# Four edits to a one-core decoder layer: the dt projection in column groups, differential tiles turned one head later, a split routing, and row halves in turn

## The chip, the cores and the metric

The kernel runs on one core of a Trainium2 chip. The metric is the device time of one execution in microseconds (us), and lower is better. TensorE (PE in the profile) multiplies and turns matrices, VectorE (DVE), ScalarE (ACT) and GpSimd (POOL) do the rest, and SyncE (SP) issues nearly all loads of weights. All data is float32. A matmul of the source stands in the trace as two records of the same shape, so 8 matmuls are `x16`; a transpose is one record.

## The reference

One layer of a hybrid decoder over 512 tokens of width 1024. A modulated RMSNorm gives `h`, one wide projection of `h` feeds four token mixers (a chunked state space model, dilated attention, differential attention, a gated linear recurrence), and a mixture of experts follows. What the change touches:

```python
(z, xbc, dt_raw, q_b, k_b, v_b, q_c, k_c, v_c, q_d, f_d, i_d, g_d, gate_logits) = jnp.split(h @ w_in, IN_OFFSETS, axis=-1)
xbc = jax.nn.silu(causal_depthwise_conv(xbc, conv_w, conv_b))
dt = jax.nn.softplus(dt_raw.astype(f32) + dt_bias.astype(f32))      # dt_raw: 8 columns of h @ w_in
...
# differential attention, per head and block of 128 queries
attn = pr[:, :, 0] - lam * pr[:, :, 1]
return jnp.einsum("bhqk,bkhe->bqhe", attn, vf)
...
return rms_norm(o, subln_w) * (1.0 - lam_init)
...
# gated linear recurrence, 8 heads with 64 key rows each
attn = jnp.einsum("bhik,bhjk,bhijk->bhij", qi, ki, decay)
...
# routing: sigmoid scores, best group of 8, two experts in it; tokens sorted by expert into blocks
scores = jax.nn.sigmoid((t @ w_router).astype(jnp.float32))
group_score = jnp.sum(lax.top_k(sel.reshape(n_tok, N_EXPERT_GROUPS, EXPERTS_PER_GROUP), 2)[0], axis=-1)
_, idx = lax.top_k(jnp.where(in_group, sel, MASK_VALUE), TOP_K)
wts = wts / jnp.sum(wts, axis=-1, keepdims=True)
```

## The kernel before

Each engine has its own hand-written program, and semaphores tie them. The 512 tokens are four tiles of 128. The order of PE's work is the order of its program. `PROJ` lists the outputs of the input projection; each is 8 matmuls into one of two banks of PSUM, `proj_ps`, and ScalarE drains them in the same order (`drain`). Output o may start when output o-2 is drained. The weights of a unit of four outputs come by one transfer of 2 MB into one of two slots, which SyncE issues once the unit two places before is done.

**dt.** `z`, `xbc_a`, `xbc_b` come first. The third output of `xbc_b` is dt: 32 matmuls with a 128x128 block of `hT` as the stationary side and 8 columns of weights moving (L697). The convolution on VectorE waits for all of it.

**Fills.** Behind it, outputs of later projections stand as fills between the steps of a mixer: `FILL["ssd"]`, `FILL["diff"]`, and from the differential attention on, 32 merges (12 matmuls each, L721 and L726). Fill 14 of `diff` is a sum and one modulation row (`sum9`, `ada10`), fill 15 is `ada11`, `sum10`, `sum11`.

**Differential attention.** 16 steps n = 4 i + h (tile i, head h). PE does the scores of step n+1 (L799), the fill, the transposes of the mixed probabilities (L814), and the products with the values (L818). After head 3 it waits until ScalarE has squared the tile's output (L1173), VectorE has summed it (L1455), ScalarE has taken the root with a load of its table (L1175) and VectorE has scaled it (L1459); then it turns the tile with four transposes (L824), and VectorE stores it (L1461).

**Linear attention.** Eight levels. In each, 8 products q = 2 i + s (tile i, s = lower or upper 64 rows) of four matmuls each go to six banks in turn (L851), all four of one half before the other half. VectorE copies one bank after the other under a mask (L1513, `pick`) and only then is the bank free for the product six places on. Between two levels PE does one merge. VectorE first adds in the merge before (L1469, then a copy L1472 in four of the levels and an addition L1474 in the other four), and then picks.

**Routing.** Tile after tile is normalised (L1621 to L1625), turned (L948) and multiplied with the router (L956). When all four tiles are through, ScalarE takes the sigmoid (L1264) and VectorE chooses (L1648 to L1675, all tiles in one operation where it can be), computes the weights of the pairs (L1677 to L1681), and plans the blocks of experts with PE's help (L981 to L990). L1708 gives SyncE the list of experts by which it loads their weights; L1713 to L1722 make the list of tokens by which GpSimd gathers rows.

Of the kernel before, what the change touches and what calls it, by code (L numbers as in the profile page):

```python
# [16 lines left out]
P = 128  # L17
# [74 lines left out]
def build(nc, x, c, w_ada, b_ada, norm_mix_w, norm_ffn_w, w_in, conv_w, conv_b, ssd_dt_bias, ssd_a_log,  # L92
# [8 lines left out]
    with ExitStack() as ctx:  # L101
# [25 lines left out]
        quarters = sb("quarters", [P, 1])  # L127
        iota_exp = sb("iota_exp", [P, N_EXP])
# [80 lines left out]
        PROJ = [("z", C_Z, 512, 4), ("xbc_a", C_XBC, 512, 4), ("xbc_b", C_XBC + 512, 264, 3),  # L209
# [30 lines left out]
        def outputs(*names):  # L240
# [5 lines left out]
        work = outputs(*(p[0] for p in PROJ[3:N_BEFORE]))  # L246
        FILL = {"ssd": [work[a:b] for a, b in ((0, 4), (4, 6), (6, 8), (8, 11), (11, 13), (13, 15), (15, 18), (18, 20), (20, 21), (21, 23))],
                "diff": [work[a:b] for a, b in ((23, 24), (24, 25), (25, 26), (26, 27), (27, 29), (29, 30), (30, 31), (31, 32),
                                                (32, 33), (33, 35), (35, 36), (36, 37), (37, 38), (38, 39), (39, 41), (41, 44))],
# [87 lines left out]
        for g in range(3):  # L337
            for j in range(DIL_H):
# [64 lines left out]
        hot_ready, ranked, nbc_ready, ends_done, ended_ready, owners_done = (  # L403
            sem("hot_ready"), sem("ranked"), sem("nbc_ready"), sem("ends_done"), sem("ended_ready"), sem("owners_done"))
# [18 lines left out]
                "xbc_b": [xbc_raw[:, 4, 3:3 + T], xbc_raw[:, 5, 3:3 + T], dt_raw],  # L423
# [195 lines left out]
        def _(pe):  # L619
# [58 lines left out]
            def project(name, m):  # L678
# [3 lines left out]
                if name.startswith("sum"):  # L682
# [53 lines left out]
            emit(outputs("z", "xbc_a", "xbc_b"))  # L736
# [65 lines left out]

            df_scores(0)
            for n, (i, h) in enumerate(DF_STEPS):
# [6 lines left out]
                if h == 0 and i:  # L811
# [4 lines left out]
                pe.wait_ge(df_copied, n + 1)  # L816
                for b in range(i + 1):
# [970 lines left out]
```

## Time and profile before

| | us |
|---|---|
| median of 3 runs (1670.19 to 1678.08) | 1671.86 |
| the profiled execution | 1676.51 |
| its span | 1674.8 |
| PE busy in the span | 1464.6 |
| DVE busy | 425.6 |
| ACT busy | 321.2 |

The page gives a mean granted clock of TensorE per slice of the span. By the chain of work that ended last, 73% of the span is PE, 18% transfers and 4% VectorE. The span falls in three parts: up to about 1230 us PE works with few gaps; from there to 1256 us the routing runs; after that the weights of the experts stream in at 424 GB/s.

### The profile page before, as it was taken

To read this page: it belongs to the slowest core of one execution; us is meant where nothing else is said; L and a number is where in the kernel's file an instruction comes from. 1 tells how busy PE (TensorE), PEld (TensorE's weight loads), DVE (VectorE), ACT (ScalarE), POOL (GpSimd) and SP (SyncE) were. 2 spreads that over 40 slices of the span, in tenths; PEclk is the share of its full clock that TensorE was granted. 3 is DMA by queue.
4 is the path that set the end of the run, shared out by engine and by line. 5 is a ranking of instruction groups with operands and counts; after the bars stand their busy time and mean duration, and the time that the engine had idled before them with its cause. 6 is when DMAs were issued, how large, how long until landed. Compare 5 with 4: busy or idle time off the path is not lost.

```text
span 1674.8 us, 14458 instructions
## 1 busy us (share of the span) xinstructions
PE 1464.6 (87%) x5365; PEld 735.2 (44%) x5365; DVE 425.6 (25%) x847; ACT 321.2 (19%) x620; POOL 79.8 (5%) x146
## 2 busy tenths in 40 slices
PE   5999998887899999999999999999956778787872
PEld 2454544433445555545474655545433232232320
DVE  2003335333355664202010033111350101101014
ACT  3013122222263322103011031001111010101011
POOL 2000000000000000000000010000002111111110
PEclk9989999989899999999999999999967999999996
DMA  9013222112312112112121122223009999999974
GB/s 353 26 62 140 101 101 101 50 51 101 123 41 76 39 39 88 51 61 90 51 101 50 47 69 76 88 76 107 26 26 407 424 425 425 424 422 398 404 323 157
DMA packets 91571, 260.20 MB, mean 155 GB/s; under 512 B 10128, under 2 KB 35968, under 8 KB 73856
## 3 DMA queue, kind: packets, MB, share of 16 engines
q1 hardware_dynamic: 83152, 248.82, 38.3%
q0 software_dynamic: 7456, 8.51, 1.5%
q10 hardware_dynamic: 912, 2.16, 0.3%
q8 instruction: 36, 0.59, 0.1%
q14 instruction: 15, 0.12, 0.0%
HBM read 260.98 MB, written 16.30 MB: 166 GB/s over the span
## 4 chain that ended last, share of the span: by engine, by line
PE 73%; DMA 18%; DVE 4%; ACT 2%; issue 1%; SPq 1%; ACTq 0%; DVEq 0%; POOL 0%; POOLq 0%
PE proj_ps L704 19%; DMA w_ring<-in_w_expert_up 15%; PE proj_ps L721 13%; PE proj_ps L701 12%; PE proj_ps L726 7%; PE bank L1022 6%; PE bank L972 3%; PE bank L851 2%; DMA w_ring<-in_w_in 1%; PE bank L897 1%; PE proj_ps L630 1%; PE bank L799 1%; PE bank L818 1%; SPq L496 1%; PE bank L919 1%
## 5 line engine op out<-in xcount | busy, mean ns | idle before, releaser
L704 PE MATMUL proj_ps<-hT,w_ring 128*128 128x512 f32 x736 | 328.2, 606 | 2.5 <-DMA w_ring<-in_w_in 2.5
L721 PE MATMUL proj_ps<-hT,w_ring 128*128 128x512 f32 x512 | 227.9, 598 | 0.9 <-DVE branchT L1601 0.9
L704 PEld LDWEIGHTS proj_ps<-hT,w_ring 128*128 128x128 f32 x736 | 142.2, 195 | 181.2 <-issue 177.6
L701 PE MATMUL proj_ps<-w_ring,hT 128*128 128x512 f32 x448 | 199.6, 605 | 5.9 <-DMA w_ring<-in_w_in 3.6
L721 PEld LDWEIGHTS proj_ps<-hT,w_ring 128*128 128x128 f32 x512 | 96.8, 192 | 117.1 <-issue 114.9
L701 PEld LDWEIGHTS proj_ps<-w_ring,hT 128*128 128x128 f32 x448 | 101.3, 228 | 101.8 <-issue 79.5
L1022 PE MATMUL bank<-w_ring,arena 128*64 128x512 f32 x384 | 93.2, 642 | 25.1 <-DMA w_ring<-in_w_expert_up 23.9
L726 PE MATMUL proj_ps<-branchT,w_ring 128*128 128x512 f32 x256 | 115.1, 592 | 0.0
L1094 ACT ACTIVATE arena<-proj_ps 128x512 f32<-128x512 f32 x70 | 41.5, 593 | 360.6 <-PE proj_ps L704 227.7
L1022 PE MATMUL bank<-hT,arena 128*64 128x512 f32 x176 | 84.5, 636 | 21.2 <-DMA branchT<-in_w_expert_up 21.2
L1022 PE MATMUL bank<-branchT,arena 128*64 128x512 f32 x176 | 84.5, 637 | 0.0
L726 PEld LDWEIGHTS proj_ps<-branchT,w_ring 128*128 128x128 f32 x256 | 48.6, 190 | 61.2 <-issue 61.2
L1022 PEld LDWEIGHTS bank<-w_ring,arena 128*64 128x64 f32 x384 | 29.3, 147 | 88.6 <-issue 86.6
L1729 DVE TENSOR_TENSOR arena<-arena,bank 128x256 f32<-128x256 f32 x23 | 9.7, 421 | 229.4 <-ACT arena L1278 229.4
L1278 ACT ACTIVATE arena<-bank 128x256 f32<-128x256 f32 x23 | 8.8, 383 | 307.7 <-PE bank L1022 307.7
L1090 ACT ACTIVATE arena<-proj_ps 128x512 f32<-128x512 f32 x32 | 19.1, 597 | 234.0 <-PE proj_ps L721 234.0
L1469 DVE TENSOR_TENSOR arena<-arena,proj_ps 128x512 f32<-128x512 f32 x32 | 22.0, 687 | 151.6 <-PE proj_ps L726 151.3
L1735 DVE TENSOR_TENSOR arena<-bank,arena 128x512 f32<-128x512 f32 x46 | 31.8, 691 | 110.9 <-PE bank L1037 110.9
L1022 PEld LDWEIGHTS bank<-hT,arena 128*64 128x64 f32 x176 | 24.8, 146 | 78.6 <-issue 75.4
L1037 PE MATMUL bank<-arena 128*64 128x512 f32 x192 | 43.8, 598 | 15.1 <-ACT arena L1281 14.0
L972 PE MATMUL bank<-w_ring,arena 128*128 128x512 f32 x128 | 55.4, 592 | 0.0
L1037 PE MATMUL bank<-branchT,arena 128*64 128x512 f32 x176 | 40.2, 598 | 13.8 <-ACT arena L1281 11.5
(380 smaller groups left out, 1348.0 us busy)
## 6 DMA issues: line engine op xcount, KB each, us to landing
w_ring<-in_w_in SPq DMA_DIRECT2D x18, 2048.0 KB, 7.4
w_ring<-in_w_expert_gate SPq DMA_DIRECT2D x24, 1024.0 KB, 12.3
w_ring<-in_w_expert_up SPq DMA_DIRECT2D x24, 1024.0 KB, 16.5
arena<-in_w_expert_down SPq DMA_DIRECT2D x24, 1024.0 KB, 18.4
branchT<-in_w_expert_down SPq DMA_DIRECT2D x22, 1024.0 KB, 21.7
w_ring<-in_w_ada SPq DMA_DIRECT2D x10, 2048.0 KB, 8.8
w_ring<-in_w_in SPq DMA_DIRECT2D x16, 1024.0 KB, 4.9
hT<-in_w_expert_gate SPq DMA_DIRECT2D x11, 1024.0 KB, 11.6
```

Source lines behind the costliest of these rows:

```text
L701: mm = pe.matmul(ps[:], tokens_of(hT[:, k, :], TOKEN_MAJOR[name], m), w[:, k, :], start=(k == 0), stop=(k == KD - 1))
L704: mm = pe.matmul(ps[:], w[:, k, P * m:P * m + P], hT[:, k, :], start=(k == 0), stop=(k == KD - 1))
L721: mm = pe.matmul(proj_ps[0][:], g_slot[slot][:, k, c0:c0 + P], hT[:, k, :], start=(k == 0), stop=(k == KD - 1))
L726: mm = pe.matmul(proj_ps[1][:], m_slot[slot][:, k, c0:c0 + P], branchT[:, b * KB + k, :], start=(k == 0), stop=(k == KB - 1))
L851: mm = pe.matmul(bank[q % 6][:, P * n:P * n + P], keys[64 * s:64 * s + 64, n, P * i:P * i + P], queries[64 * s:64 * s + 64, n, P * i:P * i ...
L972: mm = pe.matmul(bank[4 + o % 2][:], merged[:, k, P * i:P * i + P], w_slot[n % 2][:, k, :], start=(k == 0), stop=(k == KD - 1))
L1022: mm = pe.matmul(GU_BANK[s % 2][BLK * a:BLK * a + BLK, :], xgT[s % 2][:, k, BLK * a:BLK * a + BLK], w_wide[2 * (s % 2) + a][:, :, k, :], s ...
L1037: mm = pe.matmul(bank[4 + half][BLK * a:BLK * a + BLK, :], hidT[:, j, BLK * a:BLK * a + BLK], w_down[2 * (s % 2) + a][:, j, 512 * half:512 ...
L1090: act.activation(gate_sb[:, m % 2, :], proj_ps[0][:], ACT.Sigmoid).then_inc(gate_out, 1)
L1094: act.activation(dst, proj_ps[o % 2][:, 0:dst.shape[-1]], ACT.Copy).then_inc(proj_out, 1)
L1469: d(dve.tensor_tensor(gate_sb[:, t % 2, :], gate_sb[:, t % 2, :], proj_ps[1][:], ALU.mult), merge_mul)
L1735: dve.tensor_tensor(yb[s][:, c], bank[4 + half][:], bc_gate2[:, c], ALU.mult).then_inc(y_ready, 1)
```

## The change

- `xbc_b` moves ahead of `xbc_a`, and its third output is made by `dt_rows`: eight matmuls with 32 columns of weights as the stationary side (dt is the last 8 of them), 512 tokens moving, in four column groups. The result is drained to `ada_acc[1]`, and a new output `sum_dt` behind `xbc_a` adds the four groups and turns them with four matmuls against `dt_quarters`. One small reduction on VectorE makes `dt_quarters` at the start.
- In the differential attention a tile's four transposes come after head 0 of the next tile, and its store on VectorE in head 1 (`df_store`). The last tile is turned behind a new fill 16, that takes `ada11`, `sum10`, `sum11` from fill 15, which keeps `ada10`; fill 14 keeps `sum9`.
- In the linear attention the two halves alternate matmul by matmul, into two banks, and both wait for the picks that free both banks.
- Sigmoid and choice run for tiles 0 to 2 first and for tile 3 apart. The counts of the experts come before the ranks on PE (`counted`), the expert list before the list of tokens on VectorE, and the pairs' weights last.

```diff
-        PROJ = [("z", C_Z, 512, 4), ("xbc_a", C_XBC, 512, 4), ("xbc_b", C_XBC + 512, 264, 3),
+        PROJ = [("z", C_Z, 512, 4), ("xbc_b", C_XBC + 512, 264, 3), ("xbc_a", C_XBC, 512, 4), ("sum_dt", 0, 32, 1),
...
+            def dt_rows(ps, w):
+
+                for r in range(2):
+                    for g in range(4):
+                        k = 4 * r + g
+                        mm = pe.matmul(ps[32 * g:32 * g + 32, :], w[:, k, 232:264], hT[:, k, :], start=(r == 0), stop=(r == 1))
+                return mm
...
+                elif name == "sum_dt":
+                    for a in range(NT):
+                        mm = pe.matmul(ps[:, 8 * a:8 * a + 8], ada_acc[1][:, P * a:P * a + P], dt_quarters[:], start=True, stop=True)
...
                 elif (name, m) == ("xbc_b", 2):
-                    for a in range(NT):
-                        for k in range(KD):
-                            mm = pe.matmul(ps[:, 8 * a:8 * a + 8], hT[:, k, P * a:P * a + P], w[:, k, 256:264],
-                                           start=(k == 0), stop=(k == KD - 1))
+                    mm = dt_rows(ps, w)
...
-                if h == 0 and i:
+                if h == 1 and i:
                     pe.wait_ge(df_out, i)
...
+                if h == 0 and i:
+                    pe.wait_ge(df_ready, i)
...
-                if h == DIFF_H - 1:
-                    pe.wait_ge(df_ready, i + 1)
-                    for j in range(KB):
-                        mm = pe.transpose(bank[4][:, P * j:P * j + P], df_o[:, P * j:P * j + P], ident[:])
-                    mm.then_inc(df_oT, 1)
-
-
+                if h == 0 and i:
+                    turn_df_o()
+
+
+            emit(FILL["diff"][NT * DIFF_H])
+            pe.wait_ge(df_ready, NT)
+            pe.wait_ge(df_copied, NT * DIFF_H)
+            turn_df_o()
...
-                    for s in range(2):
-                        q = 8 * lv + 2 * i + s
-                        if q >= 6:
-                            pe.wait_ge(hg_pick, q - 5)
-                        for n in range(NT):
-                            mm = pe.matmul(bank[q % 6][:, P * n:P * n + P], keys[64 * s:64 * s + 64, n, P * i:P * i + P],
+                    q = 8 * lv + 2 * i
+                    if q >= 6:
+                        pe.wait_ge(hg_pick, q - 4)
+                    for n in range(NT):
+                        for s in range(2):
+                            mm = pe.matmul(bank[(q + s) % 6][:, P * n:P * n + P], keys[64 * s:64 * s + 64, n, P * i:P * i + P],
                                            queries[64 * s:64 * s + 64, n, P * i:P * i + P], start=True, stop=True)
-                        mm.then_inc(hg_score, 1)
+                            if n == NT - 1:
+                                mm.then_inc(hg_score, 1)
...
+                if h == 1 and i:
+                    df_store(i - 1)
...
+            early, late = slice(0, NT - 1), slice(NT - 1, NT)
+            group_scores(early)
             h2T_out(3)
...
+            choose(early)
+            group_scores(late)
+            choose(late)
```

PE's order at the end of tile 0 of the differential attention, before: L818 are products with the values, L824 the turning of the tile, L799 scores, L637 a sum, L630 a modulation row, L704 a projection.

```order
72 L814 MATMUL bank<-ident,arena 128x128
73 L818 MATMUL bank<-arena 128x128
74 L824 MATMUL bank<-ident,arena 128x128 x4
75 L799 MATMUL bank<-arena 128x256 x2
76 L637 MATMUL proj_ps<-quarters,ada_acc 128x1 x4
77 L630 MATMUL proj_ps<-w_ring,c_act 32x512 x8
78 L814 MATMUL bank<-ident,arena 128x128 x2
79 L818 MATMUL bank<-arena 128x128 x2
80 L799 MATMUL bank<-arena 128x256 x2
```

The same place after; L837, L817, L810, L646, L631 and L831 are the lines that were L818, L824, L799, L637, L630 and L814.

```order
74 L831 MATMUL bank<-ident,arena 128x128
75 L837 MATMUL bank<-arena 128x128
76 L810 MATMUL bank<-arena 128x256 x2
77 L646 MATMUL proj_ps<-quarters,ada_acc 128x1 x4
78 L631 MATMUL proj_ps<-w_ring,c_act 32x512 x8
79 L831 MATMUL bank<-ident,arena 128x128 x2
80 L837 MATMUL bank<-arena 128x128 x2
81 L817 MATMUL bank<-ident,arena 128x128 x4
82 L810 MATMUL bank<-arena 128x256 x2
```

The turning has moved behind a step's scores, fill, transposes and products.

VectorE after the choice of experts, before: L1677 to L1681 are the pairs' weights, L1688 to L1694 and L1697, L1698 the plan of blocks, L1708 the expert list.

```order
525 L1677 TENSOR_TENSOR arena<-arena 128x256
526 L1678 TENSOR_REDUCE small<-arena 128x4
...
540 L1697 COPY endc<-bank 64x1
541 L1698 TENSOR_SCALAR arena<-iota_blk,endc 64x80
542 L1700 TENSOR_TENSOR arena<-arena 128x64
543 L1701 TENSOR_SCALAR arena<-arena 128x64
544 L1703 TENSOR_TENSOR arena<-bank,arena 128x256
...
549 L1708 TENSOR_SCALAR arena<-bank 1x80
```

After, with L1737 and L1738 for the old L1697 and L1698, and L1742 for L1708:

```order
541 L1724 MEMSET endc 64x1
542 L1730 TENSOR_SCALAR nbc<-bank 64x1
...
547 L1737 COPY endc<-bank 64x1
548 L1738 TENSOR_SCALAR arena<-iota_blk,endc 64x80
549 L1739 TENSOR_SCALAR n_pairs_f<-arena 1x1
550 L1740 TENSOR_SCALAR n_pairs<-n_pairs_f 1x1
551 L1742 TENSOR_SCALAR arena<-bank 1x80
552 L1744 TENSOR_TENSOR arena<-arena 128x64
```

The expert list now stands before seven operations of the token list, and the pairs' weights no longer stand ahead of the plan.

## Rows read from the trace of the kernel before

**Rows 1.** Windows: stretch, length, busy per engine (records), granted clock, DMA share, GB/s.
```profile
core 0: us, PE busy (x) PEld busy (x) DVE busy (x) ACT busy (x) POOL busy (x), PEclk, DMA share, GB/s
110.90:122.30 11.40, 11.40 (x65) 11.37 (x64) 0.00 (x0) 0.60 (x1) 0.00 (x0) 0.60 0.01 1
122.30:126.90 4.60, 4.60 (x7) 2.02 (x8) 4.00 (x8) 1.48 (x2) 0.00 (x0) 0.50 0.63 210
520.80:645.00 124.20, 124.15 (x705) 75.21 (x706) 82.47 (x108) 36.61 (x30) 0.00 (x0) 1.00 0.16 52
1256.00:1600.00 344.00, 264.90 (x1198) 103.25 (x1200) 37.88 (x65) 37.27 (x83) 53.69 (x89) 0.93 1.00 415
```

**Rows 2.** The chain that ended last: start, length, what.
```profile
111.09 11.36 PE proj_ps L697 x64
122.45 29.86 PE proj_ps L704 x64
...
750.91 27.48 PE proj_ps L701 x64
```

**Rows 3.** Timeline of PE: start, length, line, tiles, shape, records [idle before, releaser].
```profile
440.18 1.13 PE L799 MATMUL bank<-arena 64*128 64x512 f32 x4
441.24 1.05 PE L637 MATMUL proj_ps<-quarters,ada_acc 128*128 128x1 f32 x8
...
453.05 1.92 PE L630 MATMUL proj_ps<-w_ring,c_act 128*32 128x512 f32 x16
```

**Rows 4.** Timeline of PE at the ends of differential tiles 0, 1 and 2.
```profile
325.02 0.49 PE L818 MATMUL bank<-arena 128*128 128x128 f32 x2 [0.37 <-ACT arena L1170]
...
328.71 1.11 PE L824 MATMUL bank<-ident,arena 128*128 128x128 f32 x4 [3.21 <-DVE arena L1459]
...
334.77 3.64 PE L630 MATMUL proj_ps<-w_ring,c_act 128*32 128x512 f32 x16 [1.99 <-ACT mod L1094]
...
370.76 1.11 PE L824 MATMUL bank<-ident,arena 128*128 128x128 f32 x4 [3.21 <-DVE arena L1459]
...
373.39 8.46 PE L704 MATMUL proj_ps<-hT,w_ring 128*128 128x512 f32 x16
...
417.37 1.11 PE L824 MATMUL bank<-ident,arena 128*128 128x128 f32 x4 [3.21 <-DVE arena L1459]
...
420.43 7.13 PE L701 MATMUL proj_ps<-w_ring,hT 128*128 128x512 f32 x16
```

**Rows 5.** Timeline of PE and DVE in two levels of the linear attention.
```profile
536.86 5.04 PE L851 MATMUL bank<-arena 64*128 64x128 f32 x64
...
538.25 5.00 DVE L1513 COPY_PREDICATED arena<-level_mask,bank 128x512 f32<-128x512 uint32 x8
541.82 7.13 PE L721 MATMUL proj_ps<-hT,w_ring 128*128 128x512 f32 x16
...
583.24 5.04 PE L851 MATMUL bank<-arena 64*128 64x128 f32 x64
...
584.90 5.00 DVE L1513 COPY_PREDICATED arena<-level_mask,bank 128x512 f32<-128x512 uint32 x8
```

**Rows 6.** Timeline of all engines in the routing and the first pairs of experts.
```profile
1233.01 3.67 PE L956 MATMUL bank<-arena,hT 128*128 128x64 f32 x16 [0.85 <-DVE hT L1629]
...
1237.66 2.27 DVE L1651 MAX8 arena<-arena 128x8 f32<-128x8 f32 x32
...
1246.46 1.22 PE L981 MATMUL bank<-arena,upper_strict 128*128 128x256 f32 x2 [9.79 <-DVE arena L1675]
...
1253.71 0.23 DVE L1708 TENSOR_SCALAR arena<-bank 1x80 uint32<-1x80 f32 x1
...
1256.16 0.37 SPq L496 DMA_DIRECT2D w_ring<-in_w_expert_gate  x1
...
1257.54 3.72 PE L995 MATMUL bank<-arena 128*128 128x88 f32 x16 [6.16 <-DVE arena L1716]
...
1303.07 7.09 PE L1022 MATMUL bank<-w_ring,arena 128*64 128x512 f32 x32 [1.03 <-DMA w_ring<-in_w_expert_up]
```

More of the change, by code:

```diff
@@ L681, in project @@
                 ps = proj_ps[o % 2]
-                if name.startswith("sum"):
+                if name == "sum_dt":
+                    pe.wait_ge(proj_out, out_ready("xbc_b"))
+                elif name.startswith("sum"):
                     pe.wait_ge(proj_out, out_ready("ada" + name[3:]))
@@ L734, in emit @@
                         project(name, m)
-            emit(outputs("z", "xbc_a", "xbc_b"))
+            emit(outputs("z", "xbc_b", "xbc_a", "sum_dt"))
             emit(FILL["ssd"][0])
@@ L801, in df_scores, with turn_df_o @@
                 mm.then_inc(df_score, 1)
+            def turn_df_o():
+                for j in range(KB):
+                    mm = pe.transpose(bank[4][:, P * j:P * j + P], df_o[:, P * j:P * j + P], ident[:])
+                mm.then_inc(df_oT, 1)
             df_scores(0)
@@ L1112, in _ @@
             act.wait_ge(h_ready, KD)
-            drain(outputs("z", "xbc_a", "xbc_b"))
+            drain(outputs("z", "xbc_b", "xbc_a", "sum_dt"))
             for t in range(6):
@@ L1260, in _, with score @@
                 h2T_out(i)
+            def score(tiles):
+                act.wait_ge(routed, tiles.stop)
+                act.activation(scores[:, tiles, :], bank[2][:, N_EXP * tiles.start:N_EXP * tiles.stop].rearrange("p (i e) -> p i e", e=N_EXP),
+                               ACT.Sigmoid).then_inc(scored, 1)
             sum_squares(3)
+            score(slice(0, NT - 1))
             h2T_out(3)
-            act.wait_ge(routed, NT)
-            act.activation(scores, bank[2][:, 0:NT * N_EXP].rearrange("p (i e) -> p i e", i=NT), ACT.Sigmoid).then_inc(scored, 1)
+            score(slice(NT - 1, NT))
             act.wait_ge(plan_ready, 2)
@@ L1643, in _ @@
             norm_tile(3)
-            h2T_out(3)
-            dve.wait_ge(scored, 1)
-            d(dve.tensor_tensor(sel, scores, over(bc[:, B_RB:B_RB + N_EXP], NT), ALU.add))
-            for i in range(NT):
-                for g in range(GROUPS):
-                    (d if (i, g) == (NT - 1, GROUPS - 1) else d.free)(dve.max(best8[:, GROUPS * i + g, :], sel[:, i, 8 * g:8 * g + 8]))
-            best = best8[:].rearrange("p (i g) m -> p i g m", i=NT)
-            d(dve.tensor_tensor(grp_score, best[:, :, :, 0], best[:, :, :, 1], ALU.add))
@@ L1663, in _ @@
-            groups = sel.rearrange("p i (g e) -> p (i g) e", g=GROUPS)
-            d(dve.tensor_tensor(groups, groups, along(grp_pen.rearrange("p i g -> p (i g)"), 8), ALU.add))
-            for i in range(NT):
-                last_tile(i)(dve.max(top8[:, i, :], sel[:, i, :]))
-            for i in range(NT):
-                last_tile(i)(dve.max_index(top_i[:, i, :], top8[:, i, :], sel[:, i, :]))
-            d(dve.tensor_copy(top_f[:], top_i[:]))
-            for s in range(2):
-                (d if s else d.free)(dve.tensor_tensor(hot[s], over(iota_exp[:], NT), along(top_f[:, :, s], N_EXP), ALU.is_equal))
@@ L1679, in _, with group_scores @@
-            d(dve.tensor_reduce(pair_z, pair_s, AX_X, ALU.add))
-            d(dve.reciprocal(pair_z, pair_z))
-            d(dve.tensor_tensor(pair_s, pair_s, along(pair_z, 2), ALU.mult))
+            def group_scores(tiles):
+                dve.wait_ge(scored, 1 if tiles.start == 0 else 2)
+                n, own = tiles.stop - tiles.start, range(tiles.start, tiles.stop)
+                d(dve.tensor_tensor(sel[:, tiles, :], scores[:, tiles, :], over(bc[:, B_RB:B_RB + N_EXP], n), ALU.add))
+                for i in own:
+                    for g in range(GROUPS):
+                        (d if (i, g) == (own[-1], GROUPS - 1) else d.free)(dve.max(best8[:, GROUPS * i + g, :], sel[:, i, 8 * g:8 * g + 8]))
```

89 lines of the change are left out of this document (56 added, 33 removed).

## The prediction

> **What bounds the kernel now.** I read the windows first, to find where PE is the bound and where it is not. Through the linear attention PE is busy 124.15 of 124.20 us at a granted clock of 1.00, and from 1256 us on PE is busy 265 of 344 us while the transfer engines are busy all the time at 415 GB/s [rows 1]. So up to the routing a microsecond taken from PE's chain is a microsecond of the kernel; behind it only an earlier start of the weights counts. Then I read the chain for the dt output and its surroundings [rows 2], the timeline of PE for prices of the forms that the change uses [rows 3], the ends of the differential tiles for who releases PE [rows 4], and the linear attention and the routing for PE and VectorE side by side [rows 5, 6].
>
> **dt in column groups.** Removed: L697 holds PE for 11.36 us [rows 2]. It moves 8 columns per load of a 128x128 block, and the clock falls to 1.2 GHz under it (mean 0.60 in its stretch, 0.50 in the 4.6 us behind it [rows 1]). Therefore the 64 records of L704 behind it take 29.86 us where 64 such records take 27.48 at 2.4 GHz [rows 2]: 2.4 more, together 13.7. Added: `dt_rows` has the form of a modulation row (L630, 16 records, 32 columns stationary, 512 moving): 1.9 us. `sum_dt` has the form of L637 but 8 columns moving instead of one: 1.05 us [rows 3], or up to 1.6 if it ran at the price of L697 at half clock (11.36/64 for each of 8 records, 1.4, and its end). I take 1.0. The drain of `dt_rows` hides under `xbc_a`, four outputs of 27.48/4 = 6.9 us; without that cover it would cost 0.6. The convolution starts 0.2 us behind the last output as before, and the fill of four `q_c` outputs covers it as before. Sum: 13.7 - 2.9 = **10.8** (10 to 11.3).
>
> **Tiles turned one head later.** At each tile's end PE idles 3.21 us for VectorE's L1459, and then the turning takes 1.11 at half clock, the scores behind it too [rows 4]. What is late next differs by tile, since fills differ.
> Tile 1: L818 ends at 370.76 - 3.21 = 367.55. Scores follow at once (0.85), so the fill L704 starts at 368.4 instead of 373.39: 5.0. It also runs at full clock, 7.13 instead of 8.46: 1.3. The turning comes back one step later in running work, 0.5. Net 5.8. VectorE is ready in time: it is free at 370.7 and needs about 4 us of masks and mixing, while the fill lasts until 375.4.
> Tile 2: 417.37 - 3.21 + 1.06 = 415.2 instead of 420.43, less 0.5: 4.7.
> Tile 0: its fill is a sum and L630, and L630 waits until ScalarE has drained the output two places before, which stands behind the exponentials of the next scores [rows 4]. These need VectorE's masks. VectorE is busy with the tile until 328.7 either way; the scores came 2.4 later than that, now they are there. So L630 starts 2.4 earlier, less 0.5: 1.9.
> Tile 3: the wait of 3.2 us goes under `ada11` and two sums (1.92 + 2 x 1.05 [rows 3]), but the sums now wait for drains that stand behind ScalarE's root of this tile, and step 14 has only a sum as cover. I take 3.3. At half clock throughout these small pieces the end would come 1 later than before; with nothing waiting it is 5 earlier.
> The store (0.75) is moved past VectorE's masks of the next head; behind it stand that head's mixing and PE's transposes, both under a fill. Sum: **15.7** (11 to 19).
>
> **Row halves in turn.** Four records of L799, two on each half with 512 columns, take 1.13 us, where four in a row would take 4 x 27.48/64 = 1.7 [rows 2, 3]: halves in turn overlap. A record of 128 columns is worth 0.11 (L637: 1.05 for 8). Today a level's 64 records take 541.82 - 536.86 = 4.96 [rows 5], that is 0.078 each: the halves already overlap where one group follows the other. Fully overlapped they would need 32 x 0.11 = 3.5. But there are six banks: after 24 pairs (2.65 us) the next pair waits for two picks. VectorE starts to pick 1.39 us behind the block's start, or 1.66 where the merge is added, and a pick takes 5.00/8 = 0.63 [rows 5]. Two are through at 2.7 (3.0); with 0.3 for the release and a first load that nothing covers, and 7 slots, the merge behind starts at 3.9 (4.15). Gain 1.1 in three levels, 0.8 in four, 0.1 in the first, where VectorE comes later still: **6.6** (0 if the new order overlaps no better, 11.7 if no pick held it).
> The Trainium skill (TensorEngine Tiling, PSUM Bottleneck) says that tiling speeds up the matmuls but not the emptying of PSUM, which can become the bottleneck. It speaks against this part of the change, and the picks of 5.00 us per level agree with it. By the packing model of the skill alone (TensorE: Matmul & The Clock Gate, Measured speedup vs the span model), in which two tiles take the time of one, this part would give about 11.7 and not 6.6.
>
> **Routing.** From the end of L956 (1236.68) to the release of L981 (1246.4) are 9.7 us of VectorE's choice for four tiles [rows 6]. Now tiles 0 to 2 are chosen beside L956: their 24 maxima (2.27 x 24/32 = 1.7) fall in the 2 us in which VectorE waited for the turned tile, and the rest of some 5.2 us runs from 1233.0 to 1238.2. Tile 3 alone has one sigmoid, 8 maxima (0.6) and 14 operations of about 0.22 to 0.3: about 4.1, ready at 1242.3. Gain 4.1. From there to the expert list (1253.94) were 7.5. Now PE's counts are there after 1.0 instead of 2.6, the ends of the blocks wait for the ranks' matmuls that PE has queued ahead (until 2.9), and L1742 follows at 4.2, since the token list stands behind it: 3.3. The weights (1256.16) start 7.4 earlier. The token list comes 4.7 earlier only (L995 at 1257.54). That does no harm: the third pair's matmuls wait for their weights at 1303.07 [rows 6], not for tokens, and the transfers never pause. So the stream's start sets the end: **7.4** (4.7 to 8).
>
> **The sum.** 10.8 + 15.7 + 6.6 + 7.4 = 40.5 us of the profiled execution's 1676.51, which stands 4.65 above the median. Against the median: 1671.86 - 40.5 = 1631.4 us, 2.4% faster. Stretches of half clock after short waits may come or go as everything shifts; one of 3.4 us in dense work is worth 1.7, and I allow two either way.
>
> **The rivals.**
> Picks do not hold PE. If VectorE starts picking sooner, the linear attention gives 10 to 11.7: 1626 to 1628. For it: the first product's bank is complete well before the pick begins. Against: VectorE's pick stands behind L1469, which waits for the merge's own end. 10%.
> The tokens hold the experts. If pair 0, at 4.7 earlier, leaves the transfer engines a gap before the third pair's weights, the routing gives 4.7, and with a second gap none: 1634 to 1639. For it: the third pair's loads are issued only when pair 0's first products are done. Against: a DMA share of 1.00 with backlog [rows 1]. 10%.
> The clock at the tile ends. If PE's small pieces around the moved turnings leave the clock low for longer, the differential attention gives 8: 1639. For it: L824 and L630 run at half speed today [rows 4]. 9%.
> Slower than before: the clock in the linear attention. Half-height matmuls in shorter blocks could let the clock fall to 1.2 GHz in each level, as L697 did. A level's block and merge, 3.9 + 10.3 us, then take 14.2 more; it decides from 40.5/8 = 5.1 us per level on, that is when over a third of each level's work runs at half clock. All eight levels: 1631 + 8 x 14.2 = 1745. Against it: the same records hold a clock of 1.00 over 124 us [rows 1]. 2%.
>
> **How the numbers follow.** Forecast 69%, rivals 10, 10, 9 and 2%. The likeliest case alone spans 1626 to 1637. The range takes in the first three rivals: 1623 to 1640. About 0.5% is what a measurement of this kernel can tell from no change; every case but the last lies beyond it on the fast side, and I leave 2% for a sum of small losses. Faster 96%, same 2%, slower 2%.
>
> **What would show it.** The dt rows: 16 records of 32x512 in 1.9 us, with no half clock behind them. The turning should show no idle time for L1459 before tiles 1 and 2. A level's block should be near 3.9 or 4.15 us, with a wait for the picks after its 48th record; a block of 3.5 or of 5 proves the picks or the overlap wrong. The first expert weights should be issued some 14 us after the turned tile 3 begins L956 (23.15 before, 15.8 now). If the routing's gain shows there but not at the end, the transfers had a gap.

## The result, and where the forecast and the trace part

| | median us | lowest to highest |
|---|---|---|
| before | 1671.24 | 1670.19 to 1678.08 |
| changed | 1644.99 | 1644.17 to 1645.96 |

The ratio is 0.9835, with a 95% interval of 0.9807 to 0.9862: 1.65% faster. I had forecast 1631.4 (1623 to 1640), so the gain is 26.3 us and not 40.5. Both kernels were measured a second time for the study: 1672.28 and 1642.92, ratio 0.9829 (0.9815 to 0.9842).

To find the missing time I cut the span at points that both programs have, in two traces of each. The starts are read from the chain of waits, the timelines of PE and SP. A gain is before minus changed.

| stretch | before | changed | forecast | gain |
|---|---|---|---|---|
| start to the first output of `z` | 39.39, 40.49 | 41.17, 40.42 | 0 | -0.9 |
| to the end of `q_c` (holds the dt output) | 112.94, 110.10 | 101.11, 101.06 | 10.8 | 10.4 |
| to the first differential scores | 136.11, 134.50 | 136.54, 135.64 | 0 | -0.8 |
| to the first block of the linear attention | 232.41, 231.03 | 219.30, 216.79 | 15.7 | 13.7 |
| to the first output behind it | 174.06, 174.06 | 167.52, 167.51 | 6.6 | 6.5 |
| to the output of the last projections (96 records) | 469.17, 469.15 | 469.88, 469.85 | 0 | -0.7 |
| to the first expert weights issued | 92.08, 92.06 | 84.92, 84.92 | 7.4 | 7.1 |
| to the last `y_rows` store | 388.68, 388.11 | 393.96, 394.20 | 0 | **-5.7** |
| to the end | 29.96, 30.00 | 29.80, 30.41 | 0 | -0.1 |

Three of the four parts stand near the forecast, the turned tiles 2 us below. The two traces of the kernel before differ by 2.8 us in the dt stretch, so the gain there is 9.0 or 11.8 us and 10.4 only as a mean. What no term of mine held is the last but one row: the experts start 7.1 us earlier and then need 5.7 us more.

The chain of the changed kernel around the dt output (start, length, what), which answers to [rows 2]; the line numbers have moved, L704 is L715 and L701 is L712:

```profile
70.52 13.73 PE proj_ps L715 x32
84.25 1.85 PE proj_ps L640 x16
86.11 27.66 PE proj_ps L715 x64
113.77 0.79 PE proj_ps L705 x8
114.56 27.71 PE proj_ps L715 x64
```

L640 (`dt_rows`) takes 1.85 us, L705 (`sum_dt`) 0.79, and the 64 records behind each take 27.7, the price at 2.4 GHz. L697's 11.36 are gone.

The timeline of PE of the changed kernel at the ends of tiles 0 and 1 (start, length, line, tiles, shape, records, idle before and releaser). L817 is the turning (L824 before), L810 the scores, L646 a sum, L631 a modulation row. It answers to [rows 4]:

```profile
315.87 1.05 PE L646 MATMUL proj_ps<-quarters,ada_acc 128*128 128x1 f32 x8
322.18 3.64 PE L631 MATMUL proj_ps<-w_ring,c_act 128*32 128x512 f32 x16 [5.25 <-ACT mod L1115]
325.75 0.69 PE L831 MATMUL bank<-ident,arena 128*128 128x128 f32 x2
326.91 1.22 PE L837 MATMUL bank<-arena 128*128 128x128 f32 x4 [0.47 <-ACT arena L1191]
327.92 1.06 PE L817 MATMUL bank<-ident,arena 128*128 128x128 f32 x4
328.91 1.23 PE L810 MATMUL bank<-arena 64*128 64x256 f32 x4
330.07 7.66 PE L715 MATMUL proj_ps<-hT,w_ring 128*128 128x512 f32 x16
...
367.14 0.60 PE L817 MATMUL bank<-ident,arena 128*128 128x128 f32 x4
...
368.51 1.05 PE L646 MATMUL proj_ps<-quarters,ada_acc 128*128 128x1 f32 x8
373.12 3.64 PE L631 MATMUL proj_ps<-w_ring,c_act 128*32 128x512 f32 x16 [3.56 <-ACT mod L1115]
...
381.34 7.63 PE L712 MATMUL proj_ps<-w_ring,hT 128*128 128x512 f32 x16
```

No turning waits for VectorE any more (3.21 us in each tile before). But look at the lengths behind the two waits that are left. Behind 5.25 us of idle time everything runs at half speed until about 331: L631 takes 3.64 instead of 1.92 [rows 3], the turning 1.06 instead of the 0.60 that it takes at 367.14. The windows show the same (length, busy per engine, granted clock, DMA share, GB/s):

```profile
296.00:315.00 19.00, 17.90 (x51) 7.90 (x50) 4.91 (x18) 3.77 (x13) 0.00 (x0) 1.00 0.00 0
315.00:334.00 19.00, 13.28 (x52) 6.41 (x53) 8.17 (x25) 6.96 (x16) 0.00 (x0) 0.64 0.64 221
355.00:368.00 13.00, 11.95 (x44) 6.07 (x44) 5.44 (x14) 6.03 (x11) 0.00 (x0) 1.00 0.10 27
368.00:389.00 21.00, 16.86 (x59) 7.52 (x56) 8.19 (x21) 4.12 (x12) 0.00 (x0) 0.76 0.50 184
```

The levels of the linear attention in PE's timeline, which answer to [rows 5] (L871 is L851):

```profile
498.12 2.95 PE L871 MATMUL bank<-arena 64*128 64x128 f32 x48 [0.69 <-ACT arena L1218]
502.54 1.16 PE L871 MATMUL bank<-arena 64*128 64x128 f32 x16 [1.47 <-DVE arena L1547]
...
514.13 3.95 PE L871 MATMUL bank<-arena 64*128 64x128 f32 x64
...
557.25 4.21 PE L871 MATMUL bank<-arena 64*128 64x128 f32 x64
```

3.95 and 4.21 where 5.04 stood, with the wait behind the 48th record open to see in the first block: VectorE's picks (L1547) hold PE for 1.47 us there. In the four blocks of 4.21 the 49th record starts 0.38 us behind the 48th (560.31 and 559.93), where the pace before is 0.11 from pair to pair, so the picks hold PE for some 0.3. In the three blocks of 3.95 it starts 0.11 behind (516.92 and 516.81) and no wait for the picks shows: the second pick ends at 516.86, just in time.

The routing, in the timeline of PE and SP, which answers to [rows 6] (L977 is L956, L497 is L496):

```profile
1204.50 3.67 PE L977 MATMUL bank<-arena,hT 128*128 128x64 f32 x16 [0.91 <-DVE hT L1663]
...
1220.44 0.37 SPq L497 DMA_DIRECT2D w_ring<-in_w_expert_gate  x1
...
1224.61 3.72 PE L1016 MATMUL bank<-arena 128*128 128x88 f32 x16 [6.71 <-DVE arena L1759]
```

From the logits of tile 3 to the first weights 15.9 us (23.2 before; forecast 15.8). And then the stream. The windows of 160 us in the middle of the experts, of the kernel before and of the changed one:

```profile
1300.00:1460.00 160.00, 127.33 (x577) 47.83 (x575) 18.03 (x30) 17.45 (x40) 24.30 (x40) 0.96 1.01 425
```

```profile
1300.00:1460.00 160.00, 126.13 (x564) 47.35 (x564) 16.67 (x28) 16.43 (x38) 22.97 (x38) 0.95 1.02 418
```

The transfer engines are busy all the time in both (share 1.01 and 1.02), yet move 425 and 418 GB/s. There is no gap, so my rival of tokens that hold the experts is out. The prediction had named a gap as what it would mean if the gain showed at the first weights and not at the end; it does show there, 5.7 us are lost behind them, and there is no gap. It isn't the routing's doing either, or not only: in the changed kernel `w_in`'s loads of 2 MB take 7.8 us (median of 18, from issue to landing) instead of 7.4, long before the routing. Either this belongs to the execution, or something in the change slows every transfer.

### The profile page after: what moved, and what is told of

Its sections match the earlier page's. It is cut to its first block, busy times and chain, and to the rows that moved or that the text cites. A ratio compares the mean times of both kernels' runs of the same rounds, so it can differ in the third digit from the quotient of the medians.

```text
span 1644.2 us, 14398 instructions
## 1 busy us (share of the span) xinstructions
PE 1441.6 (88%) x5325; PEld 713.8 (43%) x5325; DVE 428.1 (26%) x858; ACT 322.2 (20%) x622; POOL 80.1 (5%) x146
## 4 chain that ended last, share of the span: by engine, by line
PE 73%; DMA 17%; DVE 5%; ACT 3%; issue 1%; SPq 1%; ACTq 0%; DVEq 0%; POOL 0%; POOLq 0%
PE proj_ps L715 20%; DMA w_ring<-in_w_expert_up 14%; PE proj_ps L732 13%; PE proj_ps L712 12%; PE proj_ps L737 6%; PE bank L1043 6%; PE bank L993 3%; DMA w_ring<-in_w_in 1%; PE bank L918 1%; PE bank L871 1%; PE bank L837 1%; PE proj_ps L631 1%; PE bank L940 1%; PE bank L810 1%; SPq L497 1%
## 5 line engine op out<-in xcount | busy, mean ns | idle before, releaser
L715 PE MATMUL proj_ps<-hT,w_ring 128*128 128x512 f32 x736 | 325.5, 602 | 2.8 <-DMA w_ring<-in_w_in 2.8
L715 PEld LDWEIGHTS proj_ps<-hT,w_ring 128*128 128x128 f32 x736 | 141.0, 193 | 179.9 <-issue 175.9
L712 PE MATMUL proj_ps<-w_ring,hT 128*128 128x512 f32 x448 | 198.9, 603 | 5.3 <-DMA w_ring<-in_w_in 3.1
L712 PEld LDWEIGHTS proj_ps<-w_ring,hT 128*128 128x128 f32 x448 | 101.0, 227 | 100.6 <-issue 78.9
```

Of the source, the lines that this page charges most:

```text
L712: mm = pe.matmul(ps[:], tokens_of(hT[:, k, :], TOKEN_MAJOR[name], m), w[:, k, :], start=(k == 0), stop=(k == KD - 1))
L715: mm = pe.matmul(ps[:], w[:, k, P * m:P * m + P], hT[:, k, :], start=(k == 0), stop=(k == KD - 1))
```

## The experiments

There are thirteen runs. The time of each stands beside runs of the kernel before on the same chip (1671.6 to 1674.3). "The stream" is the time from the first expert weights issued to the landing of the last `w_expert_up`; GB/s are those of the window 1300 to 1460. The other six runs stand in their own sections.

| | large tiles moved by | median us | GB/s | stream us |
|---|---|---|---|---|
| e1 before, again | 0 | 1673.05 | 425 | 372.5 |
| e6 before, moved | +32 bytes | 1676.68 | 419 | 376.7 |
| e2 changed, again | +32 | 1642.92 | 418 | 377.0 |
| e5 changed, small tile last | 0 | 1635.77 | 425 | 372.2 |
| e7 changed | +64 | 1641.06 | 420 | 375.7 |
| e12 changed | +128 | 1638.60 | 419 | 375.7 |
| e13 as e5, lower | -256 | 1636.93 | 425 | 372.7 |

### e1 and e2: both kernels again

No edit in either.

> The kernel before, unchanged, profiled a second time. Open is why the change gave 26.3 us by the medians and 30.6 by the two profiled executions, and why the experts' transfers ran at 418 GB/s in the changed kernel's trace against 425 before. Theory A (the rate and the 1.8 us at the head belong to the single execution or the chip it ran on): this trace, taken beside the changed kernel, again shows a rate that is not 425 but that of its neighbours in this call (within 0.5%), and the first L701 may start 1 to 2 us later than 39.39. Theory B (the change slows the stream): this trace shows 425 GB/s at 1276 to 1476 us while the changed kernel beside it shows 418. Median 1671 either way; under A the span of this profile should be within 2 us of that median, not 5 above it.

> The changed kernel, unchanged, as the base for the kernels that undo one part each. Theory A: the same transfer rate as the kernel before in this call, within 0.5%; median 1645. Theory B: 418 GB/s again while the kernel before shows 425. In both the first L497 is issued 16 us after L977 of tile 3 begins, and the linear attention's blocks take 3.88 us.

The kernel before: 1673.05 us, ratio to its own other runs 1.0005 (0.9996 to 1.0014). The changed one: 1642.92. On one chip, the first again had 425 GB/s and the second 418, in the windows of e1 and e2:

```profile
1300.00:1460.00 160.00, 126.76 (x574) 47.55 (x570) 18.04 (x30) 17.45 (x40) 23.45 (x40) 0.96 1.01 425
```

```profile
1300.00:1460.00 160.00, 125.30 (x570) 47.27 (x568) 17.35 (x29) 17.46 (x40) 21.96 (x36) 0.96 1.01 418
```

So theory A falls: the rate belongs to the program. Theory B stands as far as it goes, without saying what in the change does it. The 1.8 us at the head do belong to the execution (40.49 and 40.42 here), and so do 2 us of the price of L697, which took 9.39 us in this trace of before against 11.36.

### e3: the routing as before

```diff
+            dve.wait_ge(scored, 1)
+            d(dve.tensor_tensor(sel, scores, over(bc[:, B_RB:B_RB + N_EXP], NT), ALU.add))
...
-            early, late = slice(0, NT - 1), slice(NT - 1, NT)
-            group_scores(early)
             h2T_out(3)
-            choose(early)
-            group_scores(late)
-            choose(late)
```

(with the sigmoid in one, PE's matmuls for ranks ahead of the counts, and `blk_exp` behind the ranks)

> The changed kernel with the routing of before (choice for four tiles at once, token list ahead of the expert list). Theory A (the stream's start sets the end, and the rate is not the change's doing): the first weights are issued 7.2 us later, and the end comes 7.2 us later too: 1645 + 7.2 = 1652. Theory B (the earlier weights gain little at the end, since the stream then runs slower or pauses for the token list): the first weights are issued 7.2 us later but the stream runs at 425 GB/s again, so the end comes only 2 us later: 1647.

1650.23 us, 7.3 more than e2, at 419 GB/s. In its trace:

```profile
1202.80 3.68 PE L977 MATMUL bank<-arena,hT 128*128 128x64 f32 x16 [0.85 <-DVE hT L1657]
1216.26 1.22 PE L1002 MATMUL bank<-arena,upper_strict 128*128 128x256 f32 x2 [9.79 <-DVE arena L1703]
...
1225.94 0.37 SPq L497 DMA_DIRECT2D w_ring<-in_w_expert_gate  x1
```

23.1 us from the logits to the weights, as before. The routing's gain of 7.1 us arrives at the end in full, and without the part the stream is as slow. Here theory A's price was right and theory B's 2 us wrong: the stream's loss is not the routing's.

### e4: the tiles turned at once, as before

```diff
-                if h == 0 and i:
-                    turn_df_o()
-            emit(FILL["diff"][NT * DIFF_H])
-            pe.wait_ge(df_ready, NT)
-            pe.wait_ge(df_copied, NT * DIFF_H)
-            turn_df_o()
+                if h == DIFF_H - 1:
+                    pe.wait_ge(df_ready, i + 1)
...
```

> The changed kernel with each differential tile turned at once, as before (the last fill of 39 to 41 together, too). The traces give 13.1 us for this part, from the start of the first fill to the end of the first level; the forecast had 15.7. Theory A (the traces' stages add up): 1645 + 13.1 = 1658. Theory C (about half of that difference is granted clock that falls where it likes, and not this part's work): without the part, stretches at 1.2 GHz fall otherwise, and the difference is between 8 and 17: 1653 to 1662. The trace tells how much of it is clock: idle time before L824 four times 3.2 us is the part's own.

1652.79 us, 9.9 more than e2. From the first scores to the first block 230.26 us, against 216.79 in e2: 13.5, so the stretch answers to theory A. The end shows less, since three things went the other way: e2 had 1.3 more in the loads ahead of the tiles (135.64 against 134.30) and 0.85 more in the projections behind, and the last pair of experts ran at 1.2 GHz in e2 (8.73 us) and at 2.4 in e4. That is theory C's scatter. Over all traces at hand the stretch takes 231.4 with tiles turned at once (4 traces, 230.26 to 232.41) and 218.5 with tiles turned later (9 traces, 216.79 to 219.92). By these means the part is worth 12.9 us, not 15.7.

### e5, e6, e7: where the large tiles lie

What e2, e3 and e4 share, and before has not, is the dt part or the row halves. The dt part declares a tile of 8 columns ahead of `hT`, `branchT`, `w_ring` and `arena`, into which all weights are loaded. In the compiled programs `w_ring0` begins at byte 83200 of each partition before, and at 83232 in the changed kernel.

e5:

```diff
-        dt_quarters = sb("dt_quarters", [P, 8])
...
         arena = sb("arena", [P, ARENA])
+        dt_quarters = sb("dt_quarters", [P, 8])
```

e6, in the kernel before:

```diff
         quarters = sb("quarters", [P, 1])
+        shift = sb("shift", [P, 8])
```

e7:

```diff
-        dt_quarters = sb("dt_quarters", [P, 8])
+        dt_quarters = sb("dt_quarters", [P, 16])
```

(the first 8 columns are used)

> The changed kernel with the declaration of dt_quarters moved behind the arena, nothing else. Seen so far: the experts' transfers run at 425 GB/s in both traces of the kernel before and at 418 or 419 in all traces that hold the new 8-column tile, also without the routing and without the turned tiles, and w_in's 2 MB take 7.5 to 7.8 us instead of 7.3 to 7.4, from the start on. Theory D (the tile of 32 bytes per partition, declared ahead of hT, branchT, w_ring and arena, moves these off a multiple of 64 bytes, and their transfers slow down): moved behind them it brings back 425 GB/s; 394 us from the first weights to the last y_rows become 388, so 1643 - 5.8 = 1637. Theory E (something else in the changed program slows the stream, such as the dt part's order of loads or the row halves): 418 again, 1643.

> The kernel before with an unused tile of 8 columns declared in the same place, so that hT, branchT, w_ring and arena lie 32 bytes per partition further; no instruction differs. Theory D: 418 GB/s instead of 425 in the experts, 1672.5 + 5.8 = 1678. Theory E: 425, 1672.5.

> The changed kernel with dt_quarters of 16 columns instead of 8 in the place where it is, of which 8 are used: the large tiles lie 64 bytes further than before the change, on a multiple of 64 bytes but no longer of 128. Theory D with 64 bytes as the step that counts: 425 GB/s, 1637. With 128 bytes or more as the step: 418 or less, 1643 or more. Theory E: 418, 1643.

The windows of e5, and below of e6:

```profile
1300.00:1460.00 160.00, 123.50 (x576) 46.69 (x574) 18.05 (x30) 17.46 (x40) 23.51 (x40) 0.98 1.01 425
```

```profile
1300.00:1460.00 160.00, 126.86 (x566) 46.95 (x562) 17.63 (x29) 15.72 (x36) 24.30 (x40) 0.95 1.02 419
```

Theory D holds in both directions. One line moved makes the changed kernel 7.1 us faster (1635.77, ratio to before 0.9782, 0.9769 to 0.9795), and an unused tile makes the kernel before 4.5 us slower (ratio 1.0033, 1.0021 to 1.0046) with not one instruction changed. Of e5's gain (6.8 us by the traces) 4.8 are the stream, 2.2 the stretch that holds the loads ahead of the differential tiles (133.39 us instead of 135.64), and 1.6 that the last pair of experts ran at 2.4 GHz (7.09 us instead of 8.73); its differential tiles took 2.3 more than those of e2. The edit is shown to cause the first of these, since the stream is 4.2 us longer in e6 too (376.7 against 372.5 in e1). In the second, the changed kernels at +32 bytes take 134.3 to 136.5 us, those on a multiple of 256 bytes that have the dt part 133.4 to 134.0. The last two come and go without the edit.

e6's executions stand in two groups, four from 1675.9 to 1676.7 us and three from 1680.7 to 1680.8. The profiled one is of the upper group, and its dt matmuls (L698 there) took 11.32 us, as L697 did in the profiled execution of the kernel before (1676.51). In e1, profiled at 1671.20, they took 9.39:

```profile
111.32 11.32 PE proj_ps L698 x64
```

```profile
110.97 9.39 PE proj_ps L697 x64
```

e7 shows that 64 bytes are not the step that counts: 420 GB/s.

### e12 and e13: which step counts

```diff
-        dt_quarters = sb("dt_quarters", [P, 8])
+        dt_quarters = sb("dt_quarters", [P, 32])
```

e13, on top of e5:

```diff
-        iota_exp = sb("iota_exp", [P, N_EXP])
...
         dt_quarters = sb("dt_quarters", [P, 8])
+        iota_exp = sb("iota_exp", [P, N_EXP])
```

> The changed kernel with dt_quarters of 32 columns in its place, so that the large tiles lie 128 bytes further than before the change. e7 (64 bytes) had 420 GB/s and 391.3 us from the first weights to the last y_rows, against 394.0 for 32 bytes and 387.8 for none. If multiples of 128 bytes are what counts: 425 GB/s, 1636. If a larger step counts (the tiles of before lie on a multiple of 256): 420 to 422 GB/s and 1638 to 1641.

> The kernel of e5 with the declaration of iota_exp (64 columns) moved behind the arena too, so that hT, branchT, w_ring and arena lie 256 bytes lower than in the kernel before. Shifts of 32, 64 and 128 bytes gave 418, 420 and 420 GB/s. If a multiple of 256 bytes is what the transfers need: 425 GB/s, the last weights 372 to 373 us after the first issue, and 1636 as e5. If instead the exact place of before is special, or a larger step counts: 420 GB/s, 375.7 us and 1639 to 1641.

128 bytes do not bring the rate back (419 GB/s, stream 375.7), 256 do (425, 372.7; 1636.93 us). The windows of e12 and e13:

```profile
1300.00:1460.00 160.00, 128.24 (x570) 47.83 (x566) 18.04 (x30) 17.46 (x40) 22.20 (x38) 0.94 1.02 419
```

```profile
1300.00:1460.00 160.00, 123.45 (x574) 46.71 (x572) 18.04 (x30) 17.46 (x40) 24.30 (x40) 0.98 1.01 425
```

Before, and in e5 and e13, the large tiles begin on a multiple of 256 bytes; at every other place tried, the transfers lose 1.2 to 1.6%. The Trainium skill (DMA: Bandwidth & Descriptors, How a descriptor splits into AXI transactions) says that descriptors are cut into transactions at multiples of 256 bytes, and that one that doesn't start there costs extra beats; the step of 256 agrees with these runs. It says this of reads, while the tiles moved here are written, and by its count of beats the loss would grow from 32 to 128 bytes, which here it does not. So the step is shown and its mechanism stays open. Whether all four large tiles need it, or one, wasn't tried.

### e8: without the dt part

The 64 matmuls of 8 columns are back, `dt_quarters` is gone, the order of `PROJ` too; the rest is the changed kernel.

```diff
-                    mm = dt_rows(ps, w)
+                    for a in range(NT):
+                        for k in range(KD):
+                            mm = pe.matmul(ps[:, 8 * a:8 * a + 8], hT[:, k, P * a:P * a + P], w[:, k, 256:264],
+                                           start=(k == 0), stop=(k == KD - 1))
```

> The changed kernel without the dt part: dt in 64 matmuls of 8 columns as before, and no dt_quarters, so that the large tiles lie where they lay. The part's own work is worth 10.8 by the forecast, and 9 to 11.8 by the stages of the traces so far (L697 took 11.36 us in one trace of before and 9.39 in the other). Theory D: the stream gets 5.8 us of that back, so 1643 + 10 - 5.8 = 1647, at 425 GB/s. Theory E with the dt part innocent: 418 GB/s and 1653.

1648.58 us at 425 GB/s: 5.7 slower than the changed kernel and 12.8 slower than e5. Of the 12.8, 9.1 are the dt stretch (110.23 against 101.14) and 1.7 the last pair of experts at 1.2 GHz. So the part gives 9 to 12 us on PE and, with the place of its tile, takes about half or more of that back. Its chain, against the one of the changed kernel above:

```profile
69.65 41.20 PE proj_ps L704 x96
110.85 9.29 PE proj_ps L697 x64
120.14 30.33 PE proj_ps L704 x64
```

### e9: without the row halves, on e5

```diff
-                    for n in range(NT):
-                        for s in range(2):
+                    for s in range(2):
+                        q = 8 * lv + 2 * i + s
+                        if q >= 6:
+                            pe.wait_ge(hg_pick, q - 5)
+                        for n in range(NT):
```

> The kernel of e5 (dt_quarters declared last, 1635.8 us) with the row halves of the linear attention in the order of before. By the blocks of the traces (3.88 against 4.96 us in three levels, 0.82 of each period in four) the part gives 6.5: 1642.3. Rival: halves in turn take more than they show, because VectorE has the picks later and the merges in between wait; then 1639 or less.

1643.14 us, 7.4 more than e5. The blocks are back at 4.96 us and the stretch from the first block to the last is 6.5 us longer, in this pair of traces as in every other; another 1.7 is the last pair of experts, at 1.2 GHz in e9. The part gives its 6.5.

### e10: PE kept busy in the waits of the tiles, on e5

```diff
+            WARM = {"sum7": 5, "sum8": 3, "sum9": 3}
...
                 elif name.startswith("sum"):
+                    for _ in range(WARM.get(name, 0)):
+                        pe.matmul(ps[:], ident[:], hT[:, 0, :], start=True, stop=True)
                     mm = sum_quarters(ps, 0, ada_acc[int(name[3:]) % 2])
```

> The kernel of e5 with 5, 3 and 3 matmuls of 512 columns (0.86 us each), whose result is overwritten, ahead of sum7, sum8 and sum9 in the differential tiles, where PE otherwise stands idle for 5.2, 3.6 and 3.9 us. Open is why the turned tiles gave 12.6 us and not 15.7. Theory F (the waits that are left, for the drain of an output, leave PE at 1.2 GHz for the pieces behind them: L631 3.64 instead of 1.9, scores, turning and 0.5 us of the next output): the pieces run at full clock, L631 takes 1.9; some 3 us at tile 0, 3 at tile 1, 1 at tile 3, of which a part is given back as waits for the softmax: 4 to 7 us faster, 1629 to 1632. Theory G (the loss lies in the waits themselves, which are as long anyway): L631 at 1.9 but the next waits longer by as much, and no change: 1635.8.

1626.65 us, 9.1 faster than e5, ratio to before 0.9733 (0.9719 to 0.9746). The same place as above, tile 0, in its timeline (L710 are the added matmuls):

```profile
312.39 4.56 PE L710 MATMUL proj_ps<-hT,ident 128*128 128x512 f32 x10
316.79 0.95 PE L646 MATMUL proj_ps<-quarters,ada_acc 128*128 128x1 f32 x8
318.69 1.92 PE L631 MATMUL proj_ps<-w_ring,c_act 128*32 128x512 f32 x16 [0.95 <-ACT mod L1119]
320.54 0.44 PE L835 MATMUL bank<-ident,arena 128*128 128x128 f32 x2
321.45 0.71 PE L841 MATMUL bank<-arena 128*128 128x128 f32 x4 [0.47 <-ACT arena L1195]
322.00 0.60 PE L821 MATMUL bank<-ident,arena 128*128 128x128 f32 x4
322.53 0.70 PE L814 MATMUL bank<-arena 64*128 64x256 f32 x4
323.17 2.41 PE L719 MATMUL proj_ps<-hT,w_ring 128*128 128x512 f32 x5
```

L631 starts 6.3 us behind the scores in both kernels: the wait for ScalarE is as long, only filled. From L631 to the next output it is 4.48 us instead of 7.89. The stretch to the first block falls from 219.07 to 208.95 us. Theory F holds and was priced too low, theory G falls: with PE idle for 3.6 to 5.3 us in three places, 10 us go to the clock behind them.

### e11: the same around the logits of tile 3

```diff
+            def keep_warm(n, cols=T):
+                for _ in range(n):
+                    pe.matmul(proj_ps[0][:, 0:cols], ident[:], level_mask[:, 0:cols // P, :].rearrange("p l t -> p (l t)"), start=True, stop=True)
             for i in range(1, NT):
+                if i == NT - 1:
+                    keep_warm(1, 256)
                 route(i)
                 if i + 1 < NT:
+                    if i + 1 == NT - 1:
+                        keep_warm(2)
                     turn_h2(i + 1)
+            keep_warm(5)
```

> The kernel of e10 with eight more such matmuls in the idle time of PE around the logits of tile 3 (two ahead of its turning, half of one ahead of its logits, five during VectorE's choice). Theory F: L969 1.0 instead of 2.0, L977 1.8 instead of 3.7, the counts and the block ends half as long; the first weights are issued 3 to 4 us earlier after h2 of tile 3 is ready, and the end comes as much earlier, since the stream's start sets it: 3 to 4 faster than e10. Rival: the stream has waits for tokens by now (pair 0 still has the token list and its gather ahead), and the end moves by under 1.5.

1624.85 us, the fastest of all, ratio 0.9722 (0.9709 to 0.9736); 1.8 less than e10 by the medians; the traces show 1.0 of it at the first weights (83.93 us behind the last projections, 84.93 in e10). Between the two expectations, and the reason is neither:

```profile
1187.60 1.09 PE L973 MATMUL bank<-ident,branchT 128*128 128x128 f32 x8 [0.44 <-DVE branchT L1673]
1187.97 1.73 DVE L1700 MAX8 arena<-arena 128x8 f32<-128x8 f32 x24
1189.74 0.69 DVE L1677 COPY hT<-bank 128x512 f32<-128x512 f32 x1
...
1190.49 2.00 PE L981 MATMUL bank<-arena,hT 128*128 128x64 f32 x16 [1.36 <-DVE hT L1677]
```

PE is at full clock (L973 1.09 instead of 1.97, L981 2.00 instead of 3.67). But the turned tile now is there before VectorE is through with the 24 maxima of tiles 0 to 2, so its copy L1677 is late and PE waits 1.36 us. VectorE then has work without a break until the counts, for which PE waits another 3.13 us. It has become the bound of the routing.

## Why the prediction was wrong, step by step

**dt in column groups (10.8):** the mechanism right, with L640 at 1.85 and no half clock behind. That the size fits is in part luck: 10.4 is the mean of 11.8 and 9.0. The term was read from an execution 4.65 us above the median, with L697 at 11.36, and taken off the median. Of the three other traces that have these matmuls e6 has 11.32, in an execution of its upper group, and e1 and e8 have 9.39 and 9.29. Against e1, profiled at 1671.20 us, which is 0.7 below the median that the sum started from, the part gives 9.0.

**Tiles turned one head later (15.7):** the mechanism right, the size off: 12.9. Net 5.8 at tile 1 was there when its sum began (384.46 - 368.51 = 15.95, less the 10.0 us of lead that the last fill of tile 1 had, 359.01 against 349.01). Then it was lost again: I had put the turning that comes back at 0.5 us "in running work", and did not look at what the fills before it are. In tiles 0 and 1 they are a sum and a modulation row, whose wait of 5.25 and 3.56 us leaves the work behind it at 1.2 GHz for some 9 us. Tile 0 gave 0.6 us or less where I had 1.9, tile 1 some 3 where I had 5.8, tiles 2 and 3 what I had or more. The rival of the clock at the tile ends named this cause, at 8 us and 9%; the truth lies between.

**Row halves in turn (6.6):** right, 6.5, with blocks of 3.88 and 4.15 us on the chain and the wait behind the 48th record. With the sentence of the Trainium skill that emptying PSUM can become the bottleneck (TensorEngine Tiling, PSUM Bottleneck) the wait of 1.47 us for L1547 at 502.54 agrees. The 11.7 of the packing model did not come, and the picks are only part of the reason: they hold PE in five of the eight levels, for some 2.7 us in all, so that without them the part would have given some 9 (an estimate, 6.5 + 2.7). The other part is my block of 3.5 us for full overlap. It counted 32 pairs at 0.11; the blocks that show no wait for a pick take 3.88, as the first pair and the one behind the 48th record take 0.21 each, and the block needs its end.

**Routing (7.4):** right, 7.1 at the first weights, 7.3 at the end by e3. "So the stream's start sets the end" holds as long as the stream's rate stays what it is. Of the two figures that the prediction names as the sign, "some 14 us" and 15.8 from the logits to the first weights, the second is the one of its own sum, and 15.9 came.

**The step that failed** is a term that I put at nothing without a reason: that the stream itself, and every other transfer, costs what it cost. "The transfers never pause" was true and not enough. I took the new tile of the dt part as computing and not as memory that moves others. It costs 7.1 us in the changed kernel (e5) and 4.5 in the kernel before (e6), more than the error of any of the four terms, and no rival and no bound of the range held it. With the tile out of the way the same change gives 1635.77, 4.4 above the forecast and inside its range. Between the traces of e1 and e5 the dt stretch gives 9.0 instead of 10.8 and the tiles' stretch 12.0 instead of 15.7; the projections behind the linear attention lose 0.7 (128 records in 56.7 us instead of 56.0), for which no run shows the cause, and the stretch ahead of the tiles is 1.1 shorter. The last 2 us of the miss are the measurement: the changed kernel gave 1644.99 once and 1642.92 once.

**The slower rival** (the clock in the linear attention) and **picks do not hold PE** did not come: the granted clock is 1.00 from 498 to 616 us of the changed kernel, and the part gave 6.5 and not 10.

## What to carry to other kernels

Look at what a change does to memory as at what it does to time: a small tile declared ahead of the ones that weights are loaded into moves them all, and here each of the three placements tried off a multiple of 256 bytes (32, 64 and 128 beside it) cost the expert weights 1.2 to 1.6% of their transfer rate. Declare small tiles last. And when a wait is taken away, ask which idle stretch comes next on PE, how long, and which pieces run behind it: where such a stretch can't be filled with work, matmuls without use are worth trying, since 11 of them gave 9.1 us here.

## What the runs showed of the hardware that I had not expected

- The rate of the expert weights' loads hangs on the byte at which the large tiles begin: 424 or 425 GB/s on a multiple of 256 bytes (seven programs), 418 to 420 at 32, 64 and 128 bytes beside it (six programs). The share of busy transfer engines, 1.01 to 1.02 in all, does not tell the two apart.
- The same idle stretch can cost little or much clock. At tile 1 of the kernel before, 3.55 us of it ahead of the modulation row leave that row at 3.03 us and the output behind it at 7.13, full speed. In the changed kernel 3.56 us in the same place leave the row at 3.64 and the output at 7.63 (373.12 and 381.34 above). The kernel before:

```profile
389.06 3.03 PE L630 MATMUL proj_ps<-w_ring,c_act 128*32 128x512 f32 x16 [3.55 <-ACT mod L1094]
...
395.22 7.13 PE L701 MATMUL proj_ps<-w_ring,hT 128*128 128x512 f32 x16
```

  Matmuls of 0.9 us put into the idle time kept 2.4 GHz in all three places (L631 at 1.92 behind each of them in e10).
- The last pair of experts runs at either level, 7.09 or 8.78 us, and which of the two changes between programs and traces without an edit near it. This alone moves the end by 1.7 us and spoils comparisons of single traces of that size.
